# One causal mask for two small score blocks, a reordered last value product, and four warm-up products between transpositions

### What is the reference?

```python
def fox_mixer(x, w_in, b_f, w_o):          # H = 16 heads, Dh = 64, QB = 128 queries per block
    q, k, v, f_logit = split(x @ w_in)
    c = cumsum(log_sigmoid(f_logit + b_f))
    def block(qb, cb, pb):                 # for each of the 4 blocks of queries
        s = einsum('bhqd,bhkd->bhqk', qb, k) * Dh ** -0.5
        s = s + cb[..., None] - c[:, :, None, :]
        s = where(pb[:, None] >= k_pos[None, :], s, -inf)
        return einsum('bhqk,bhkd->bhqd', softmax(s), v)
    return o @ w_o

for i in range(2):
    h = h + 0.5 * swiglu(rms_norm(h, norm_g[i, 0]), ffn_w_in[i, 0], ffn_w_out[i, 0])
    h = h + mixer_i(rms_norm(h, norm_g[i, 1]))
    h = h + 0.5 * swiglu(rms_norm(h, norm_g[i, 2]), ffn_w_in[i, 1], ffn_w_out[i, 1])
return rms_norm(h, final_g)
```

### Which lines change?

Three edits. The two small score blocks of a head (128 and 256 keys, both in bank 2) are laid side by side in the other order, so that one product with a doubled `causal` tile masks both; the block of 256 keys is scored first, and its first product clears the bank. After the last head, two half steps of the output projection are taken out from ahead of the last value product and put behind it. Four more products on the constant tile are put between the first two groups of transpositions of x.

```diff
@@ -38,9 +38,10 @@
 OUT_COLS = 3 * 256
 OUT_BODIES = 2
 FOX_FILL = {HEADS - 3: [1, 1, 1, 1, 1, 0, 1, 1], HEADS - 2: [3, 0, 0, 0, 0, 1, 1, 1],
-            HEADS - 1: [0, 0, 0, 0, 0, 1, 2, 1], HEADS: [2, 0, 0, 2, 0, 0, 2, 0]}
+            HEADS - 1: [0, 0, 0, 0, 0, 1, 2, 1], HEADS: [2, 0, 0, 2, 0, 0, 0, 0]}
 WO_KBS = [range(0, 4), range(4, 8)]
 WARM = 7
+BETWEEN = 4
 FIRST_ORDER = (0, 2, 1, 3)
 FIRST_AT = (11264, 10240)
 LAST_PAIR = (KB // 2 - 1) * len(OUT_KBS)
@@ -61,7 +62,7 @@
 
 FOX_KEYS = [(i + 1) * P for i in range(TB)]
 FOX_BANK = [2, 2, 3, 4]
-FOX_BANK_AT = [0, P, 0, 0]
+FOX_BANK_AT = [2 * P, 0, 0, 0]
 FOX_P_AT = [sum(FOX_KEYS[:i]) for i in range(TB)]
 
 
@@ -107,7 +108,7 @@
         ident = sb("ident", [P, P])
         ones = sb("ones", [P, P])
         ident_bf = sb("ident_bf", [P, P], BF16)
-        causal = sb("causal", [P, P], BF16)
+        causal = sb("causal", [P, 2 * P], BF16)
         all_masked = sb("all_masked", [P, CHUNK], BF16)
         ms = sb("ms", [P, TB])
         x_sum = sb("x_sum", [P, 2, TB])
@@ -434,8 +435,9 @@
             in_turn(4, pool.affine_select(out=ident_bf[:, :], in_=ident_bf[:, :], compare_op=ALU.not_equal,
                                           fill=1.0, base=0, pattern=[[-1, P]], channel_multiplier=1), consts_pool)
             in_turn(5, pool.memset(causal[:, :], 0.0), consts_pool)
-            in_turn(6, pool.affine_select(out=causal[:, :], in_=causal[:, :], compare_op=ALU.is_ge, fill=MASKED,
-                                          base=0, pattern=[[-1, P]], channel_multiplier=1), consts_pool)
+            both = causal[:, :].rearrange("p (b c) -> p b c", c=P)
+            in_turn(6, pool.affine_select(out=both, in_=both, compare_op=ALU.is_ge, fill=MASKED,
+                                          base=0, pattern=[[0, 2], [-1, P]], channel_multiplier=1), consts_pool)
             in_turn(7, pool.memset(all_masked[:, :], MASKED), consts_pool)
             in_turn(8, pool.memset(f32(decay[:, :]), 0.0), consts_pool)
 
@@ -536,8 +538,12 @@
                 mm.then_inc(x_turned, 1)
 
             pe.wait_ge(warm_ready, 1)
-            for _ in range(WARM):
-                pe.matmul(bank[0][:, :], warm[:, 0:P], warm[:, :], start=True, stop=True)
+            def keep_warm(count):
+
+                for _ in range(count):
+                    pe.matmul(bank[0][:, :], warm[:, 0:P], warm[:, :], start=True, stop=True)
+
+            keep_warm(WARM)
             pe.wait_ge(ident_ready, 1)
 
             def first_half_tile(n, kb):
@@ -569,6 +575,7 @@
             def first_body():
 
                 turn_x(0)
+                keep_warm(BETWEEN)
                 turn_x(1)
                 first_half_tile(0, 0)
                 first_half_tile(0, 1)
@@ -864,9 +871,13 @@
                     nk = FOX_KEYS[i]
                     out = bank[FOX_BANK[i]][:, FOX_BANK_AT[i]:FOX_BANK_AT[i] + nk]
                     for k, part in enumerate((wide_hi, wide_lo)):
-                        pe.matmul(out, part[:, q_at:q_at + P], part[:, k_at:k_at + nk], start=k == 0, stop=False)
-                    pe.matmul(out[:, nk - P:nk], ident_bf[:, :], causal[:, :],
-                              start=False, stop=True).then_inc(scored, 1)
+                        pe.matmul(out, part[:, q_at:q_at + P], part[:, k_at:k_at + nk], start=k == 0 and i > 0, stop=False)
+                    if i >= 2:
+                        pe.matmul(out[:, nk - P:nk], ident_bf[:, :], causal[:, 0:P],
+                                  start=False, stop=True).then_inc(scored, 1)
+                    elif i == 0:
+                        pe.matmul(bank[2][:, P:3 * P], ident_bf[:, :], causal[:, :],
+                                  start=False, stop=True).then_inc(scored, 2)
 
                 def turn(t, kb):
 
@@ -919,7 +930,7 @@
                     if t:
                         steps += [("t", 0), "f"]
                     if t < HEADS:
-                        steps += [("s", 0), ("s", 1)]
+                        steps += [("s", 1), ("s", 0)]
                     if t:
                         steps += [("t", 1), "f", ("v", 0), ("t", 2), "f", ("v", 1), ("t", 3), "f", ("v", 2)]
                     steps += ["f"] * (KB - steps.count("f"))
@@ -950,6 +961,8 @@
                             turn(t - 1, s[1])
                         else:
                             value(t - 1, s[1])
+                for _ in range(2):
+                    next(fill)
                 mixer_out_stage(n - len(WO_KBS), nn + 1, fill, o_ready, 1)
 
             def window(nn):
```

### What did one profiled run look like?

The page is one execution under the profiler, slowest core; times in us unless marked ns, Lnnn a source line. Parts: engine busy times, 40 slices in busy tenths (PEclk is TensorE's granted clock), DMA queues, the critical chain, the costliest instruction groups (busy, mean ns, idle before and its releaser), DMA issues.

```text
span 1872.4 us, 24055 instructions
## 1 busy us (share of the span) xinstructions
PE 1853.3 (99%) x8715; PEld 1526.7 (82%) x8715; DVE 926.5 (49%) x1337; ACT 696.4 (37%) x1149; POOL 24.4 (1%) x44
## 2 busy tenths in 40 slices
PE   9999999999999999999999999999999999999998
PEld 7888888877776888888888888888888888888888
DVE  5444444356887544444334444434379644444332
ACT  4323323245765433232233232223267433222332
POOL 1000000000000000000000000000000000000000
PEclk9999999999999999999999999999999999999999
DMA  4222223333332323232333323223322223232332
GB/s 163 97 101 90 97 84 110 112 102 102 90 91 62 102 90 101 90 100 80 108 106 110 101 90 101 89 91 103 121 82 74 91 90 101 92 99 90 94 103 85
DMA packets 59882, 181.85 MB, mean 97 GB/s; under 512 B 7472, under 2 KB 10032, under 8 KB 59824
## 3 DMA queue, kind: packets, MB, share of 16 engines
q1 hardware_dynamic: 59680, 181.05, 30.3%
q10 hardware_dynamic: 144, 0.03, 0.0%
HBM read 171.48 MB, written 2.10 MB: 93 GB/s over the span
## 4 chain that ended last, share of the span: by engine, by line
PE 95%; DVE 2%; ACT 1%; issue 1%; DMA 0%; POOL 0%; DVEq 0%; SPq 0%; POOLq 0%
PE bank L496 89%; PE bank L867 1%; PE bank L879 1%; PE bank L895 1%; ACT scratch L1460 0%; ACT wide_hi L1410 0%; DVE scratch L2006 0%; PE bank L897 0%; PE bank L981 0%; DVE w_lo L1533 0%; PE bank L522 0%; PE bank L556 0%; PE bank L559 0%; PE bank L565 0%; DVE wmax L1956 0%
## 5 line engine op out<-in xcount | busy, mean ns | idle before, releaser
L1533 DVE TENSOR_TENSOR w_lo<-raw,w_hi 128x1024 fp32r<-128x1024 f32 (+1 forms) x343 | 392.3, 1144 | 818.5 <-ACT w_hi L1101 817.9
L1101 ACT ACTIVATE w_hi<-raw 128x1024 fp32r<-128x1024 f32 (+1 forms) x343 | 341.1, 995 | 848.2 <-PE bank L496 841.4
L496 PE MATMUL bank<-u_hi,w_hi 128*128 128x512 f32 (+1 forms) x1592 | 630.2, 396 | 0.3 <-DVE w_lo L1533 0.3
L496 PE MATMUL bank<-u_hi,w_lo 128*128 128x512 f32 (+1 forms) x1592 | 620.2, 390 | 0.0
L496 PE MATMUL bank<-u_lo,w_hi 128*128 128x512 f32 (+1 forms) x1592 | 620.0, 389 | 0.0
L496 PEld LDWEIGHTS bank<-u_hi,w_lo 128*128 128x128 f32 (+1 forms) x1592 | 298.1, 187 | 63.3
L496 PEld LDWEIGHTS bank<-u_hi,w_hi 128*128 128x128 f32 (+1 forms) x1592 | 298.6, 188 | 60.8 <-issue 1.1
L496 PEld LDWEIGHTS bank<-u_lo,w_hi 128*128 128x128 f32 (+1 forms) x1592 | 298.6, 188 | 59.7 <-issue 1.0
L496 PE MATMUL bank<-wide_hi,w_hi 128*128 128x512 f32 (+1 forms) x812 | 315.2, 388 | 1.2 <-DVE w_lo L1533 1.0
L496 PE MATMUL bank<-wide_hi,w_lo 128*128 128x512 f32 (+1 forms) x812 | 313.5, 386 | 0.0
L496 PE MATMUL bank<-wide_lo,w_hi 128*128 128x512 f32 (+1 forms) x812 | 313.5, 386 | 0.0
(11 more groups left out here) (208 smaller groups left out, 1259.4 us busy)
## 6 DMA issues: line engine op xcount, KB each, us to landing
raw<-ffn_in_dram SPq DMA_DIRECT2D x175, 512.0 KB, 3.2
raw<-ffn_out_dram SPq DMA_DIRECT2D x128, 384.0 KB, 3.0
raw<-mix_w_dram SPq DMA_DIRECT2D x51, 512.0 KB, 3.2
wide_hi<-wide_hi SPq DMA_DIRECT2D x28, 128.0 KB, 2.3
y_dram<-raw SPq DMA_DIRECT2D x8, 256.0 KB, 2.7
wide_lo<-wide_lo SPq DMA_DIRECT2D x14, 128.0 KB, 2.3
wide_hi<-wide_hi SPq DMA_DIRECT2D x7, 256.0 KB, 2.8
scratch<-x_dram SPq DMA_DIRECT2D x2, 512.0 KB, 7.9
```

Of the source, the lines that this page charges most:

```text
L496: mm = pe.matmul(out, a, b, start=first and k == 0, stop=last and k == n - 1)
L1101: act.activation(w_hi[:, slot, 0:cols], raw[:, (base + r) % RAW, 0:cols], ACT.Copy)\
L1533: dve.tensor_tensor(w_lo[:, s, 0:cols], raw[:, r, 0:cols], f32(w_hi[:, s, 0:cols]), ALU.subtract).then_inc(w_ready, 1)
```

### What were the times without the change?

| | before |
|---|---|
| median of 3 runs | 1873.79 us (1870.29 to 1875.12) |
| the profiled execution | 1874.22 us, span 1872.4 us |
| TensorE (PE) busy | 1853.3 us, 99% |
| VectorE (DVE) busy | 926.5 us, 49% |
| ScalarE (ACT) busy | 696.4 us, 37% |
| chain that ended last | PE 95%, DVE 2%, ACT 1%, issue 1% |

### What happened to the run time?

About level: a run takes 0.15% less time than it did.

| | before | after |
|---|---|---|
| median of 20 executions | 1871.49 us (1869.79 to 1875.44) | 1869.23 us (1867.93 to 1870.64) |
| the profiled execution | 1874.22 us, span 1872.4 us | 1868.03 us, span 1866.2 us |
| TensorE busy | 1853.3 us | 1849.2 us |

The ratio is 0.9985, with a 95% interval of 0.9979 to 0.9991. That is 2.8 us less, between 1.7 and 3.9 us; the two medians of the table differ by 2.26 us. The median of 20 for the kernel before is 2.3 us under the median of three that the forecast started from. The two profiled spans differ by 6.2 us, more than twice the gain, so the pair of traces can't simply be subtracted. It has to be taken apart first.

What follows compares the result with a forecast made beforehand. TensorE, busy 99% of the span, was taken to bound all three places. Savings of 0.7 + 0.8 + 1.4 = 2.9 us (0.15%) from 1873.8 us gave 1870.9 us, range 1867.3 to 1873.9 us.

Steps and rivals of the forecast that it cites:

- The value product: End of the forgetting attention: put ahead of two output half steps, it runs 1.39 us earlier; 1.4 us saved, 0.7 idle left.
- The masks: Score blocks: each of 16 heads loses one of four mask products, saving 0.05 us per head, 0.8 us in all.
- The four products: Program start: they fill TensorE's 0.91 us wait for x, the higher rate comes 2 to 4 us earlier; net 0.7 us saved.
- Their price of 0.8 us: Program start: four products of about 0.43 us, 1.7 us, fill the 0.91 us gap and delay what follows by 0.8 us.
- The way to a slower time: Start rate rises no earlier, products cost 0.8 us, shifted gaps near the last heads keep TensorE slow: about 1876 us.

### Why was the prediction right in its total, and which of its terms were not?

The main cause of the measured gain, as far as it is shown, is the last value product of the attention, put ahead of the two output half steps: it gives 1.38 us of the 2.8 us. The total was forecast at 2.9 us and measured at 2.8 us (1.7 to 3.9), but of the three terms that made it up only this one is as forecast, and the terms that the traces show add up to 1.6 us. The near agreement of the total is in good part luck. The time was forecast as 1870.9 us, from a median of three executions of before that lay 2.3 us over the median of 20, and came out at 1869.23 us.

To set chance apart, the six profiled executions of full kernels are cut at marks that all have: the eight transpositions in a row, the first scores of the first head, those of the last head, the second last value product of the last head, the first product of the output projection that needs the last pair of heads (the newest output), and the end. All values are us on TensorE; the last column is good to 0.05 us, as spans are read to 0.1 us. "15 heads" is from the first scores of the first head to those of the last.

| kernel | start to the eight | to the first head | 15 heads | to the second last value product | to the newest output | to the end |
|---|---|---|---|---|---|---|
| before | 13.15 | 426.14 | 141.50 | 16.05 | 4.08 | 1271.48 |
| value product alone | 10.40 | 426.16 | 141.57 | 14.48 | 2.69 | 1271.60 |
| masks alone | 11.45 | 426.08 | 141.39 | 14.48 | 4.06 | 1271.34 |
| full change without the products | 12.94 | 426.13 | 141.27 | 16.06 | 2.69 | 1271.21 |
| full change | 10.37 | 426.13 | 141.32 | 14.47 | 2.69 | 1271.22 |
| full change, second execution | 12.00 | 426.14 | 141.32 | 16.05 | 2.69 | 1271.30 |

The first and fourth columns change from execution to execution: between two executions of the full change by 1.63 and by 1.58 us. The two profiled executions first compared differ by 2.78 us and 1.58 us in them, which is 4.36 of their 6.2 us. The column to the newest output follows the value product and that of 15 heads the masks; the last column is taken up below.

**The value product, forecast 1.4 us: right.** The prediction read that the operand of the last value product was ready at about 597.0 us while it was issued at 598.52 us, and that TensorE then idled 2.06 us for what hangs on it. The distance from the second last value product to the first product on the newest output is 2.69 us in all four profiled executions with the edit and 4.06 and 4.08 us in the two without it, so the term is 1.38 us, and the wait left is 0.62 us, against 0.7 us forecast. With this edit alone the kernel took 0.9994 of the time before (0.9985 to 1.0003), which agrees, though the interval also holds no change; the means of 11 and 21 executions differ by 1.45 us.

**The masks, forecast 0.8 us: mis-sized.** The step that failed is the sum over the heads, "0.05 us for each head, 0.8 us in all". The saving on TensorE is even a little larger, 0.06 us for each head: the group of small score products takes 0.54 us instead of 0.60 us. It was summed as if TensorE alone paced the heads. The traces showed that the value product at the end of a head waits for ScalarE and VectorE, whose work starts ahead of the small score blocks and takes as long as before (4.45 and 4.46 us), so that wait grows by what the masks save: in the head that was traced the distance ahead of this product went from 0.31 to 0.37 us. 15 heads take 141.3 us instead of 141.5 us, a gain of 0.21 us by the means of four and two executions. The page's 99% for TensorE hid this: each head takes 9.4 us, and most of this distance of 0.3 us is covered by the modelled 0.28 us of the matmul before it. With the masks alone the kernel took 1.0011 of the time before (1.0002 to 1.002), so the whole time showed no gain from them, and why it was longer is open.

Kernels with the new masks are also 0.27 us shorter behind the attention (1271.27 against 1271.54 us by the means), where the change touches nothing. Over half of this lies at one place, ahead of scores in the window attention of layer 1 that the kernel holds back until a copy of q by DMA has landed. From the start of the product before them to their own start it is 0.69 and 0.58 us with the old masks and 0.53, 0.35, 0.53 and 0.50 us with the new ones. From the issue of the copy to these scores it is 3.54 and 3.44 us with the old masks and 3.24 to 3.39 us with the new ones. A copy that takes longer or shorter by execution can make this difference, so it isn't shown to follow the edit.

**The four products, forecast 0.7 us net: not confirmed.** The step that failed is "the unbroken work begins about 2 us earlier ... If the higher rate comes 2 to 4 us earlier, it gives back 1 to 2 us". It took the late rise of the rate in the trace of before for a property of the kernel. It is one case of several: the eight transpositions in a row began at 13.15, 12.94, 11.45 and 10.40 us in four full kernels without the products and at 10.37 and 12.00 us in two executions with them. In the trace after the change, the rate had risen before the products began. With the products taken out of the full change the median was 1869.59 us, with them 1869.97 us; in a kernel cut to its first stage it was 383.91 us without and 384.01 us with them. The means go the other way, 0.56 and 0.25 us in favour of the products, and the slowest executions are 0.8 and 0.9 us shorter with them. The traces leave room for this. Where the first four transpositions ran slow (1.09 us) and the products followed, the rate rose during the products (in the cut kernel) or by 9 us (in the full one); without the products it rose before 7.1 us in the cut kernel, and near 9.8, 12.5 and 13.2 us in three full ones. So they may take off late starts, as a mean of some tenths of a microsecond, but two such traces against four, and 5 to 11 executions, don't settle that. Their price of 0.8 us was mis-sized too: in both profiled executions of the full change x came after the products had ended, and they delayed nothing.

**Where the sum comes from.** The terms that follow the edits in the traces are 1.38 + 0.21 = 1.59 us, a little below the interval of the measured gain (1.7 to 3.9). With the 0.27 us behind the attention, which isn't shown to follow an edit, it is 1.86 us; the fastest of 20 executions before and the fastest of 20 after, 1869.79 and 1867.93 us, differ by 1.86 us too. The full change, measured again in a later comparison, took 0.999 of the time before (0.9981 to 1.0), about 1.9 us less. The rest of the 2.8 us may be chance, or lie in how often an execution starts late or drops its clock; no run here assigns it. A mean granted clock of 0.997 or less was seen in 2 of 53 executions with the shorter wait for the newest output and in 11 of 53 with the wait of 2.06 us (the executions of before whose clock was recorded, and those of the masks alone). That is no count of drops. The mean also holds the end of the program: in the profiled execution of before the granted clock was 0.55 over the last 6.4 us, with TensorE busy for 0.34 us of them, which weighs more than the 0.91 over the 20 us with the drop. Whether the shorter wait avoids drops was not tested.

**The way to a slower time** that was named, a rate that rises no earlier while gaps near the last heads keep TensorE slow, did happen in part: the second profiled execution of the full change has the drop behind the waits of 1.05 and 0.70 us, and lost 1.58 us by it. The profiled execution of before had the same drop (0.91 of the clock from 580 to 600 us in both), so it is no price of the change.

### What carries over to other kernels?

Ahead of an exposed chain through other engines, issue the product that starts the chain as soon as its operand is there and put independent work behind it: this gain could be read to 0.1 us from the time the operand was ready and the wait that followed. A saving on the busiest engine can be taken up by the next wait in the same period, as that of the masks mostly was, so look for the product that another engine releases, even where the page shows 99% busy. Before a term rests on when TensorE's rate rises or falls, profile the same kernel more than once, since here the start alone differed by 2.75 us between kernels with the same start, as much as the whole change gained.

### What did the runs show of the hardware?

- With seven equal warm-up products from about 1.2 us on in every kernel, the rate rose at different times. With the value product alone it had risen by the first transpositions (four in 0.67 us from 4.76 us), in the full change during them (four in 0.87 us from 4.97 us); with the masks alone it rose near 9.8 us, and in the kernel before near 13.2 us. The two levels show as products 0.43 us and 0.23 us apart, those of 1.2 and 2.4 GHz. The Trainium skill, page "TensorE: Matmul & The Clock Gate", section "What's actually happening", says that the hardware judges activity in windows that run freely and don't begin with the kernel, so that the moment of the rise depends on where the first matmul falls. The traces agree that the moment isn't fixed by the kernel; that windows are the reason, they can't show. The section gives the variation as ±500 ns; here, with waits for x of 0.2 to 1.5 us behind the warm-up products, it was about 8 us, from near 4.8 us to near 13.2 us, and the measurement decides.
- The granted clock of the windows view stands at 1.00 in the first 10 us of the kernel before, while its products are 0.43 us apart there. The low rate of the start has to be read from the distances of the products.
- Two waits of 1.05 and 0.70 us, ending 1.7 us apart, were followed by a drop of the clock in one execution of the full change, and the same waits (1.05 and 0.69 us) by none in another. With the drop, the stretch from the last head's scores to the second last value product took 16.05 us, without it 14.47 us.
- The second group of transpositions, which waits for a transfer of x, began between 6.56 and 8.34 us in the six profiled executions of full kernels, which all have the same transfers.
